# A two-layer encoder with split fp32 weights: three rounded weight tiles, a token's own term as a sum by ones, and two more operations on ScalarE

## The chip, the cores and the metric

The kernel runs on one core of a Trainium2 chip. The core has five engines that run their own instruction streams and meet at semaphores: TensorE (PE), VectorE (DVE), ScalarE (ACT), GpSimd (POOL) and SyncE (SP), which issues the transfers. The metric is the device time of one execution in microseconds (us).

## The reference

Two layers of the same form follow one another; x is 256 tokens by 2048 channels, fp32. Each layer projects the normalized x with one wide matrix, runs three token mixers (A: dilated window attention; B: windowed attention with a sink; C: a gated recurrence in both directions), projects each, mixes them by gates, projects once more and adds the normalized result to x.

```python
for layer in range(DEPTH):
    xn = rms_norm(x, pre_norm[layer])
    proj = xn @ w_in[layer]                       # 2048 x 18944
    ya = dilated_attention(qa, ka, va) * silu(a_gate)
    ob, _ = banded_window_attention(qb, kb, vb, B_HALF_WINDOW, sink=sink_logits[layer])
    yb = ob * silu(b_gate)
    yc = hgrn2_bidirectional(c_q, c_ff, c_fb, c_i, c_gate, lb_all[layer], hgrn_norm[layer])
    g = sigmoid(merge)
    y = g[0] * (ya @ w_branch_a) + g[1] * (yb @ w_branch_b) + g[2] * (yc @ w_branch_c)
    out = y @ w_out[layer]
    x = x + rms_norm(out, post_norm[layer])

# the recurrence of mixer C, per head and direction, f in (0, 1) by channel:
#   log_f = logaddexp(log lb, log1p(-lb) + log_sigmoid(z)),  k = (1 - lb) * sigmoid(-z)
#   S_t = diag(f_t) S_(t-1) + k_t v_t^T,   o_t = S_t^T silu(q_t)
```

## The kernel before, in words

**Products.** Every product with a weight is done in three: x and the weight are each split into a part rounded to fp32r (hi) and the rest (lo), and PE adds x_hi·w_hi, x_lo·w_hi and x_hi·w_lo. The weights come in tiles of 1 MB (128x2048, four blocks of 128 rows by 512 columns). A step uses one tile: 16 matmuls 128x512 with w_hi (`hi_pass`) and 8 with w_lo (`lo_pass`), for the two halves of 128 tokens. There are NSTEPS = 184 steps in a layer, 368 in all, and nearly all of PE's time is these. A chunk is 512 columns of a product; its steps stand one after the other, and two PSUM accumulators alternate between chunks. `end_of` gives the step in which a chunk ends.

**Feeding.** SP issues the tile g into one of four landing buffers (`raw`) as soon as step g-4 is done. In step s, right after step s-1 is done, ACT rounds tile s+1 into one of two `w_hi` buffers (`hi`), and then DVE (columns 0 to 1280) and POOL (the rest) subtract it in place (`lo`), which gives w_lo. Those three stand first in each engine's stream of the step; what else the step has for the engine comes behind it. At the seam between the layers, the second step's tile is rounded and subtracted in pieces, half of it by DVE, so that PE can begin on a piece.

**The order of the rest** is written out by step number. The sorter is a small permutation that turns the tokens' norms into another order; after step 4 (APART_AT) PE multiplies it with those norms (L1248, side<-small,wide). The step behind needs them to evacuate its accumulator. DVE makes the sorter (L1009) behind the lower bounds of the forget gates (L892 to L905), POOL makes the inverse norms; both from ACT's sums of squares (L639).

**The recurrence** works on four units of two heads each, a unit every 15 steps: unit u begins at step REC[u] = 80, 95, 110, 125. With d = s - REC[u]: at d=2 DVE forms exponents RX and PI and clips a sum (L1035 to L1040), at d=3 ACT takes two exponentials (L816, L817), at d=4 DVE takes a max (L1044), scales q (L1047) and adds the two keys (L1048), at d=5 ACT takes the logarithm (L822, behind the load of its function table), at d=6 DVE combines (L1054). From d=7 on there are eight levels (0 to 7): POOL scans the logarithms (L595 to L598), ACT takes the decays (L834, L836), DVE multiplies q with a decay (L1074, `mixed`) and PE makes the 128x128 products of a level (side<-arena, a burst of four fp32 products, eight records) in the following step. PE's burst stands between `hi_pass` and `lo_pass` of its step. The burst at step REC[u]+7 is l=-1: a token's own term, keys(-1) with q, of which only the diagonal remains; levels 0 to 7 overwrite the rest of it by masks (L1067, L1070).

**The end of a layer.** y, the mixed sum, is turned into the layout that PE needs in four quarters (`turns`), three by DVE in blocks of 32x32 (STREAM_TRANSPOSE), the last by eight PE transposes (L1470). Then 16 steps make the four chunks of the output.

```python
TURN_B = [UNITS[-1] + 6, UNITS[-1] + 8]
REC = [TURN_B[1] + 2 + 15 * u for u in range(4)]
FIRST_LEVEL = 7
```

## Time and profile before

| what | value |
|---|---|
| median of 3 runs | 2173.27 us (2173.22 to 2173.32) |
| profiled execution, own time | 2173.16 us |
| its span | 2171.3 us, at a granted clock of 0.999 |
| PE busy | 2162.0 us |
| DVE busy | 1479.4 us |
| POOL busy | 1287.3 us |
| ACT busy | 1063.6 us |

PE is busy for nearly the whole span and its stream is the bulk of the chain that ended last. The times of the engines' timeline below are us from the start of the span; the second number is what the instructions of the row took together, and a bracket gives the idle time ahead of it and what ended it. Consecutive instructions of an engine overlap by about 0.1, so distances between starts are what an instruction costs.

### The profile page before, as it was taken

To read this page: it belongs to the slowest core of one execution; us is meant where nothing else is said; L and a number is where in the kernel's file an instruction comes from. 1 tells how busy PE (TensorE), PEld (TensorE's weight loads), DVE (VectorE), ACT (ScalarE), POOL (GpSimd) and SP (SyncE) were. 2 spreads that over 40 slices of the span, in tenths; PEclk is the share of its full clock that TensorE was granted. 3 is DMA by queue.
4 is the path that set the end of the run, shared out by engine and by line. 5 is a ranking of instruction groups with operands and counts; after the bars stand their busy time and mean duration, and the time that the engine had idled before them with its cause. 6 is when DMAs were issued, how large, how long until landed. Compare 5 with 4: busy or idle time off the path is not lost.

```text
span 2171.3 us, 25793 instructions
## 1 busy us (share of the span) xinstructions
PE 2162.0 (100%) x10094; PEld 1807.8 (83%) x10094; DVE 1479.4 (68%) x2131; ACT 1063.6 (49%) x1042; POOL 1287.3 (59%) x583
## 2 busy tenths in 40 slices
PE   9999999999999999999999999999999999999998
PEld 7888888888888888888878888888888888888887
DVE  7872789878656785554378637898796566865633
ACT  5434344546556554434454434345466566544443
POOL 4455544446685767666544555444576857676664
PEclk9999999999999999999999999999999999999999
DMA  8555455355444444655555554454444444546554
GB/s 322 193 193 193 172 175 184 146 176 184 167 172 176 174 175 174 252 193 187 186 213 195 192 193 175 168 181 150 181 176 175 174 174 165 185 170 250 193 186 151
DMA packets 59752, 403.66 MB, mean 186 GB/s; under 512 B 6768, under 2 KB 6896, under 8 KB 12272
## 3 DMA queue, kind: packets, MB, share of 16 engines
q1 hardware_dynamic: 59488, 401.49, 51.4%
q8 instruction: 81, 1.33, 0.2%
q10 hardware_dynamic: 144, 0.52, 0.1%
q14 instruction: 39, 0.32, 0.1%
HBM read 397.80 MB, written 4.19 MB: 185 GB/s over the span
## 4 chain that ended last, share of the span: by engine, by line
PE 98%; DMA 1%; ACT 0%; issue 0%; POOL 0%; DVE 0%; DVEq 0%; POOLq 0%; ACTq 0%
PE acc L1248 91%; PE side L1248 6%; DMA raw<-w_stream 1%; PE side L1423 0%; ACT w_hi L468 0%; PE side L413 0%; ACT xT_hi L422 0%; DVE w_lo L471 0%; POOL w_lo L471 0%; PE side L1470 0%; DVE arena L886 0%; POOL small L569 0%; ACT stage L634 0%; DVEq L483 0%; ACT w_hi L678 0%
## 5 line engine op out<-in xcount | busy, mean ns | idle before, releaser
L471 POOL TENSOR_TENSOR w_lo<-raw,w_hi 128x768 fp32r<-128x768 f32 x367 | 1064.1, 2899 | 848.9 <-ACT w_hi L468 837.9
L468 ACT ACTIVATE w_hi<-raw 128x2048 fp32r<-128x2048 f32 x365 | 699.1, 1915 | 983.9 <-PE acc L1248 976.4
L471 DVE TENSOR_TENSOR w_lo<-raw,w_hi 128x1280 fp32r<-128x1280 f32 (+1 forms) x373 | 585.8, 1572 | 595.3 <-ACT w_hi L468 592.9
L1248 PE MATMUL acc<-w_hi,xT_hi 128*128 128x512 f32 x2112 | 654.4, 393 | 0.7 <-ACT w_hi L468 0.7
L1248 PE MATMUL acc<-w_hi,xT_lo 128*128 128x512 f32 x2112 | 647.8, 389 | 0.0
L1248 PE MATMUL acc<-w_lo,xT_hi 128*128 128x512 f32 x2112 | 528.3, 392 | 0.3 <-DVE w_lo L471 0.2
L1248 PEld LDWEIGHTS acc<-w_hi,xT_lo 128*128 128x128 f32 x2112 | 396.5, 188 | 83.5 <-DVE xT_lo L432 0.2
L1248 PEld LDWEIGHTS acc<-w_hi,xT_hi 128*128 128x128 f32 x2112 | 392.5, 188 | 80.4 <-ACT w_hi L468 1.6
L1248 PEld LDWEIGHTS acc<-w_lo,xT_hi 128*128 128x128 f32 x2112 | 392.2, 188 | 79.8 <-DVE w_lo L471 1.2
L923 DVE STREAM_TRANSPOSE arena<-stage 32x256 f32<-32x256 f32 (+1 forms) x480 | 204.9, 427 | 7.1
L1248 PEld LDWEIGHTS side<-arena 128*128 128x128 f32 x864 | 118.6, 191 | 9.9
L1248 PE MATMUL side<-arena 128*128 128x128 f32 (+1 forms) x864 | 123.7, 286 | 0.0
L923 DVE STREAM_TRANSPOSE arena<-arena 32x256 f32<-32x256 f32 x192 | 83.7, 436 | 3.3 <-DVE bT_lo L1153 0.5
L1248 PE MATMUL acc<-w_hi,yT_hi 128*128 128x512 f32 x256 | 81.6, 390 | 0.0
L1248 PE MATMUL acc<-w_hi,yT_lo 128*128 128x512 f32 x256 | 81.4, 389 | 0.0
L932 DVE STREAM_TRANSPOSE wide<-wide 32x128 f32<-32x128 f32 x256 | 77.5, 303 | 4.1
L1248 PE MATMUL acc<-w_hi,xP_hi 128*128 128x512 f32 x256 | 79.0, 390 | 0.0
L1248 PE MATMUL acc<-w_hi,xP_lo 128*128 128x512 f32 x256 | 78.8, 389 | 0.0
L595 POOL TENSOR_TENSOR arena<-arena 128x256 f32<-128x256 f32 x56 | 70.6, 1261 | 13.3 <-ACT arena L836 13.3
L598 POOL TENSOR_TENSOR arena<-arena 128x512 f32<-128x512 f32 x56 | 74.0, 1321 | 4.4
L645 ACT ACTIVATE stage<-acc,small 128x512 f32<-128x512 f32 (+1 forms) x108 | 66.8, 669 | 14.3 <-DVE arena L923 14.1
L1074 DVE TENSOR_TENSOR arena<-arena 128x512 f32<-128x512 f32 x64 | 56.8, 888 | 17.0 <-ACT arena L836 17.0
(151 smaller groups left out, 1908.2 us busy)
## 6 DMA issues: line engine op xcount, KB each, us to landing
raw<-w_stream SPq DMA_DIRECT2D x366, 1024.0 KB, 4.8
x_out<-arena SPq DMA_DIRECT2D x16, 256.0 KB, 2.6
arena<-x_turned_in SPq DMA_DIRECT2D x4, 514.0 KB, 7.4
arena<-x_in SPq DMA_DIRECT2D x2, 1024.0 KB, 14.6
arena<-x_in SPq DMA_DIRECT2D x4, 512.0 KB, 5.7
wide<-post_in SPq DMA_DIRECT2D x2, 1024.0 KB, 7.0
arena<-x_out SPq DMA_DIRECT2D x4, 512.0 KB, 5.7
raw<-w_stream SPq DMA_DIRECT2D x3, 512.0 KB, 7.1
```

The costliest lines, as they stand in the source:

```text
L468: return act.activation(w_hi[:, g % 2, :], raw[:, g % LANDING, :], ACT.Copy)
L471: return eng.tensor_tensor(w_lo[:, g % LANDING, cols], raw[:, g % LANDING, cols], w_hi[:, g % 2, cols].bitcast(F32), ALU.subtract)
L595: pool.tensor_tensor(rf_lo, rf_lo, pf_up[:, :, L - 1:L].broadcast_to([P, n, L]), ALU.subtract)
L598: pool.tensor_tensor(grown, grown, crossed(PI, L, 511, l, step=0), ALU.add).then_inc(S.scanned, 1)
L645: ins = act.activation(dst[:, m], src[:, m], func, scale=scale[:, m:m + 1])
L923: ins = dve.transpose(dst[ch].rearrange("p h (m t) -> p m h t", m=MT)[:, :, :, pos], src[pos].rearrange("p m (h d) -> p m h d", d=HD)[:, : ...
L932: ins = dve.transpose(by_tile(probsT_a[b][keys_])[:, :, queries], by_tile(scores_a[b][queries])[:, :, keys_])
L1074: dve.tensor_tensor(EQ[:, 3], q, EQ[:, 0], ALU.mult).then_inc(S.mixed, 1)
L1248: return pe.matmul(out, a, b, start=start, stop=stop)
```

## The change

1. `w_hi` has three buffers (ROUNDED) in place of two, and rounding and subtraction in step s are those of tile s+2. The pieces at the seam go. `ropes` moves into the shared arena.
2. At the start, SP issues weights(3) ahead of x's first half, and x's second half, the masks and the masks of the levels each one tile later; ACT rounds a tile between the two sums of squares. DVE's and POOL's subtraction of one more tile stands ahead of lower bounds, sorter and norms.
3. The chunks out0 and out1 are done by their first three steps each, and then the last of each. y's last quarter is turned by DVE, as the others, and out0 is evacuated a step later.
4. l=-1: DVE multiplies the summed keys with q, ACT rounds the product (`products_hi`), DVE takes the rest (`products_lo`), and PE adds over the 128 channels by two fp32r products with a matrix of ones. Every row of the result is the same; the diagonal is cut out by a product with the identity where it was copied before.
5. ACT does the clip (as a Relu) and the scaling of q, at d=3.

```diff
+ROUNDED = 3
+STEPS[STEP_OF[OUT0]:STEP_OF[OUT0 + 2]] = [(OUT0 + i, q) for i in range(2) for q in range(3)] + [(OUT0, 3), (OUT0 + 1, 3)]
...
-            return act.activation(w_hi[:, g % 2, :], raw[:, g % LANDING, :], ACT.Copy)
+            return act.activation(w_hi[:, g % ROUNDED, :], raw[:, g % LANDING, :], ACT.Copy)
...
+                weights(3)
                 x_of(0)
-                weights(3)
-                x_of(1)
...
-                    if g >= 2:
-
-                        act.wait_ge(pe_step, g - 1)
+                    if g >= ROUNDED:
+                        act.wait_ge(pe_step, g - ROUNDED + 1)
                     w_hi_of(act, g).then_inc(hi_ready, 1)
...
                                 act.activation(EQ[:, 0:2], RX, ACT.Exp, scale=-1.0).then_inc(S.rec_exp, 1)
+                                act.activation(rec_views(u)[1], PI, ACT.Relu, bias=neg_ln_tiny, scale=-1.0)
+                                for h in range(2):
+                                    v = rec_views(u)[0][:, h * T:(h + 1) * T]
+                                    ins = act.activation(v, v, ACT.Copy, scale=one_lb[:, head + h:head + h + 1])
+                                ins.then_inc(S.q_scaled, 1)
                             if d == 5:
+                                act.wait_ge(S.paired, u + 1)
+                                if u:
+                                    act.wait_ge(S.grams, (LEVELS + 1) * (u - 1) + 1)
+                                act.activation(products_hi, EQ[:, 1], ACT.Copy).then_inc(S.pair_hi, 1)
                                 act.wait_ge(S.rec_prep, 2 * u + 2)
...
-                        if s < NSTEPS - 1:
-                            lo(layer * NSTEPS + s + 1)
+                        if s < NSTEPS - 1 and layer * NSTEPS + s + 2 < TOTAL:
+                            lo(layer * NSTEPS + s + 2)
                         if s == 3:
                             lower_bounds()
...
-                                link(ins)
-                                dve.tensor_scalar(z, PI, LN_TINY, 0.0, ALU.add, ALU.min).then_inc(S.rec_prep, 1)
+                                ins.then_inc(S.rec_prep, 1)
                             if d == 4:
...
-                                for h in range(2):
-                                    cols = slice(h * T, (h + 1) * T)
-                                    dve.tensor_scalar(q[:, cols], q[:, cols], one_lb[:, head + h:head + h + 1], None, ALU.mult)
-                                dve.tensor_tensor(keys(-1), EQ[:, 0], EQ[:, 1], ALU.add).then_inc(S.mixed, 1)
+                                link(dve.tensor_tensor(keys(-1), EQ[:, 0], EQ[:, 1], ALU.add))
+                                dve.wait_ge(S.q_scaled, u + 1)
+                                dve.tensor_tensor(keys(-1), keys(-1), q, ALU.mult).then_inc(S.paired, 1)
+                            if d == 5:
+                                dve.wait_ge(S.pair_hi, u + 1)
+                                dve.tensor_tensor(products_lo, keys(-1), products_hi.bitcast(F32),
+                                                  ALU.subtract).then_inc(S.pair_lo, 1)
...
-                                    ins = dve.tensor_copy(S_diag, src)
+                                    ins = dve.tensor_tensor(S_diag, ident[:, None, :].broadcast_to([P, 4, P]), src, ALU.mult)
...
+                        if l < 0:
+
+                            pe.wait_ge(S.pair_hi, u + 1)
+                            mm(dst, ones[:, :], products_hi, stop=False)
+                            pe.wait_ge(S.pair_lo, u + 1)
+                            mm(dst, ones[:, :], products_lo, start=False).then_inc(S.grams, 1)
+                            continue
+                        pe.wait_ge(S.mixed, LEVELS * u + l + 1)
...
-                        if n is not None and n not in BY_BLOCKS:
-                            _, src, blocks, _, _, _, ps = turns[n]
-
-                            pe.wait_ge(S.summed, 8)
-                            pe.wait_ge(S.rec_y, 4)
-                            for i in range(blocks):
-                                for m in range(MT):
-                                    ins = pe.transpose(ps[:, i * T + m * P:i * T + (m + 1) * P],
-                                                       src[:, m, i * P:(i + 1) * P], ident)
-                            ins.then_inc(S.branch_turned, 1)
```

ACT's order in unit 1 of the first layer, from the exponentials to the first decays, before: L816 and L817 are the exponentials, L468 the rounding of a tile, L645 the evacuation of an accumulator, L822 the logarithm, L834 the first decay.

```order
L816 ACT_TABLE_LOAD
L816 ACTIVATE arena<-arena 128x1024
L817 ACTIVATE arena<-arena 128x1024
L468 ACTIVATE w_hi<-raw 128x2048 x2
L645 ACTIVATE arena<-acc,small 128x512 x2
L822 ACT_TABLE_LOAD
L822 ACTIVATE arena<-arena,lbs 128x2x256 x2
L468 ACTIVATE w_hi<-raw 128x2048 x2
L834 ACT_TABLE_LOAD
L834 ACTIVATE arena<-arena 128x2x256
```

The same place with the change; L818 and L819 are the exponentials, L821 the Relu, L824 the scaling of q, L830 the rounding of the pair's product, L834 the logarithm, L846 the first decay.

```order
L818 ACT_TABLE_LOAD
L818 ACTIVATE arena<-arena 128x1024
L819 ACTIVATE arena<-arena 128x1024
L821 ACTIVATE arena<-arena,small 128x2x512
L824 ACTIVATE arena<-arena,lbs 128x256 x2
L471 ACTIVATE w_hi<-raw 128x2048 x2
L649 ACTIVATE arena<-acc,small 128x512 x2
L830 ACTIVATE products_hi<-arena 128x512
L834 ACT_TABLE_LOAD
L834 ACTIVATE arena<-arena,lbs 128x2x256 x2
L471 ACTIVATE w_hi<-raw 128x2048 x2
L846 ACT_TABLE_LOAD
```

Three scalings or clips more stand in front of a tile's rounding, and the rounding of the pair's product, which waits for DVE, stands in front of the logarithm.

DVE's order in the same unit before, from the clip (L1040) to level 0's product (L1074); L471 is the subtraction of a tile, L1067 the copy of l=-1.

```order
L1040 TENSOR_SCALAR arena<-arena 128x2x512
L471 TENSOR_TENSOR w_lo<-raw,w_hi 128x1280 x2
L1044 TENSOR_SCALAR arena<-arena 128x1024
L1047 TENSOR_SCALAR arena<-arena,lbs 128x256 x2
L1048 TENSOR_TENSOR arena<-arena 128x512
L471 TENSOR_TENSOR w_lo<-raw,w_hi 128x1280 x2
L1054 SCALAR_TENSOR_TENSOR arena<-arena,lbs 128x2x256 x2
L1183 SCALAR_TENSOR_TENSOR arena<-arena,acc 128x1024
L471 TENSOR_TENSOR w_lo<-raw,w_hi 128x1280
L1067 COPY arena<-side 128x512
L1074 TENSOR_TENSOR arena<-arena 128x512
```

With the change; L474 is the subtraction of a tile, L1061 the max, L1062 the sum of the keys, L1064 the product with q, L1067 the rest of it, L1074 the combination behind the logarithm, L1094 level 0's product.

```order
L474 TENSOR_TENSOR w_lo<-raw,w_hi 128x1280 x2
L1061 TENSOR_SCALAR arena<-arena 128x1024
L1062 TENSOR_TENSOR arena<-arena 128x512
L1064 TENSOR_TENSOR arena<-arena 128x512
L474 TENSOR_TENSOR w_lo<-raw,w_hi 128x1280
L1067 TENSOR_TENSOR products_lo<-arena,products_hi 128x512
L474 TENSOR_TENSOR w_lo<-raw,w_hi 128x1280
L1074 SCALAR_TENSOR_TENSOR arena<-arena,lbs 128x2x256 x2
L1203 SCALAR_TENSOR_TENSOR arena<-arena,acc 128x1024
L474 TENSOR_TENSOR w_lo<-raw,w_hi 128x1280
L1087 TENSOR_TENSOR arena<-const,side 128x512
L1094 TENSOR_TENSOR arena<-arena 128x512
```

The clip and the scaling of q are gone, and a product and a subtraction with two operands each are new; the subtraction of a tile now stands between the sum and the combination in two parts, around L1067.

SP's order at the start before, from the constants on; L487 is a tile, L493 half of x, L525 and L526 the masks.

```order
L510 DMA const<-const_in 128x256
L493 DMA arena<-x_in 128x2048
L487 DMA raw<-w_stream 128x2048
L493 DMA arena<-x_in 128x2048
L487 DMA raw<-w_stream 128x2048
L525 DMA arena<-masks_in 128x1536
L526 DMA arena<-lmasks_in 128x896
L487 DMA raw<-w_stream 128x2048 x146
```

With the change; L490 is a tile, L496 half of x, L528 and L530 the masks.

```order
L513 DMA const<-const_in 128x256
L490 DMA raw<-w_stream 128x2048
L496 DMA arena<-x_in 128x2048
L490 DMA raw<-w_stream 128x2048
L496 DMA arena<-x_in 128x2048
L490 DMA raw<-w_stream 128x2048
L528 DMA arena<-masks_in 128x1536
L490 DMA raw<-w_stream 128x2048
L530 DMA arena<-lmasks_in 128x896
L490 DMA raw<-w_stream 128x2048 x144
```

A tile stands ahead of each half of x and of each of the two masks that came right behind a tile or each other.

## Rows read from the trace of the kernel before

**Rows 1.** the chain that ended last, by engine (page, part 4)
```profile
PE 98%; DMA 1%; ACT 0%; issue 0%; POOL 0%; DVE 0%; DVEq 0%; POOLq 0%; ACTq 0%
```

**Rows 2.** PE's waits: for what, us in total, times, longest
```profile
PE acc L1248 <- ACT w_hi L468: 0.7, 3, 0.2
```

**Rows 3.** timeline of PE, step 87: start, us, line, tiles, count, idle before
```profile
...
517.56 0.61 PE L1248 MATMUL acc<-w_hi,xT_lo 128*128 128x512 f32 x2
518.02 1.05 PE L1248 MATMUL side<-arena 128*128 128x128 f32 x8
518.82 2.07 PE L1248 MATMUL acc<-w_lo,xT_hi 128*128 128x512 f32 x8
520.74 0.62 PE L1248 MATMUL acc<-w_hi,xT_hi 128*128 128x512 f32 x2
```

**Rows 4.** timeline of PE, y's last quarter
```profile
...
1005.75 1.03 PE L1470 MATMUL side<-const,arena 128*128 128x128 f32 x8
...
```

**Rows 5.** timeline of PE, the start
```profile
...
28.94 0.73 PE L1248 MATMUL acc<-w_hi,xT_hi 128*128 128x512 f32 x2 [0.24 <-ACT w_hi L468]
...
34.51 0.57 PE L1248 MATMUL side<-small,wide 128*128 128x4 f32 x4
35.32 0.73 PE L1248 MATMUL acc<-w_hi,xT_hi 128*128 128x512 f32 x2 [0.24 <-ACT w_hi L468]
...
```

**Rows 6.** timeline of ACT, the start
```profile
20.97 1.92 ACT L468 ACTIVATE w_hi<-raw 128x2048 fp32r<-128x2048 f32 x1 [3.10 <-DMA raw<-w_stream]
23.44 1.92 ACT L639 ACTIVATE wide<-arena 128x2048 f32<-128x2048 f32 x1 [0.55 <-DMA arena<-x_in]
...
26.97 1.92 ACT L468 ACTIVATE w_hi<-raw 128x2048 fp32r<-128x2048 f32 x1 [1.52 <-DMA raw<-w_stream]
...
```

**Rows 7.** timeline of DVE, the start
```profile
28.99 3.17 DVE L471 TENSOR_TENSOR w_lo<-raw,w_hi 128x1280 fp32r<-128x1280 f32 x1 [4.58 <-ACT w_hi L468]
...
33.99 0.36 DVE L1009 COPY wide<-const 128x128 f32<-128x128 f32 x2
```

**Rows 8.** timeline of PE, the seam and step 188's end
```profile
1089.12 1.67 PE L1248 MATMUL acc<-w_lo,xT_hi 128*128 128x512 f32 x4 [0.24 <-DVE w_lo L471]
1090.72 1.32 PE L413 MATMUL side<-const,arena 128*128 128x128 f32 x8
...
1115.90 0.50 PE L1248 MATMUL side<-small,wide 128*128 128x4 f32 x4
...
```

**Rows 9.** timeline of ACT, the seam
```profile
...
1107.10 1.90 ACT L639 ACTIVATE wide<-arena 128x2048 f32<-128x2048 f32 x1
...
```

**Rows 10.** timeline of ACT, recurrence unit 1
```profile
590.03 1.06 ACT L816 ACTIVATE arena<-arena 128x1024 f32<-128x1024 f32 x1 [2.36 <-DVE arena L1040]
...
598.41 1.28 ACT L822 ACT_TABLE_LOAD   x1
599.71 1.52 ACT L822 ACTIVATE arena<-arena,lbs 128x512 f32<-128x512 f32 x2
...
```

**Rows 11.** timeline of DVE, recurrence unit 1
```profile
593.87 1.49 DVE L471 TENSOR_TENSOR w_lo<-raw,w_hi 128x1280 fp32r<-128x1280 f32 x1 [2.48 <-ACT w_hi L468]
595.28 2.35 DVE L1044 TENSOR_SCALAR arena<-arena 128x1024 f32<-128x1024 f32 x1
...
604.48 3.00 DVE L1054 SCALAR_TENSOR_TENSOR arena<-arena,lbs 128x512 f32<-128x512 f32 x2
...
611.91 0.74 DVE L1074 TENSOR_TENSOR arena<-arena 128x512 f32<-128x512 f32 x1
```

**Rows 12.** timeline of POOL, recurrence unit 1
```profile
597.32 2.00 POOL L471 TENSOR_TENSOR w_lo<-raw,w_hi 128x768 fp32r<-128x768 f32 x1 [0.25 <-ACT w_hi L468]
```

**Rows 13.** timeline of PE, recurrence unit 1
```profile
...
615.92 1.05 PE L1248 MATMUL side<-arena 128*128 128x128 f32 x8
...
```

**Rows 14.** timeline of DVE, recurrence unit 3
```profile
...
804.03 0.71 DVE L1074 TENSOR_TENSOR arena<-arena 128x512 f32<-128x512 f32 x1
```

**Rows 15.** timeline of PE, recurrence unit 3
```profile
...
805.39 1.05 PE L1248 MATMUL side<-arena 128*128 128x128 f32 x8
...
```

More of the change, by code:

```diff
@@ L118 @@
 PART_AT = [10, 12, 14, 16]
-OUT0 = len(CHUNKS) - 4
 TOTAL = DEPTH * NSTEPS
@@ L1288, in lo_pass @@
                     c, q = STEPS[s]
-                    in_pieces = layer and s == 1
-                    if g and not in_pieces:
+                    if g:
                         pe.wait_ge(lo_dve, g)
@@ L1521, in stream_of @@
             parts += [t[25 + 4 * b + j], z[j]]
-    parts += list(tiles(w_out))
+    out = tiles(w_out)
+    parts += [out[0, :3], out[1, :3], out[0, 3:], out[1, 3:], out[2], out[3]]
     return np.concatenate(parts, 0).reshape(NSTEPS, P, TILE)
```

118 lines of the change are left out of this document (55 added, 63 removed).

## The prediction

> **What bounds the kernel now.** I read the chain of waits first: TensorE (PE) carries 98% of the span [rows 1], so only what PE executes, or waits for, counts. The list of PE's waits comes second: three short ones on the rounded weights, 0.7 us together [rows 2], so the span is PE's own instruction stream, at a granted clock of 0.999 of the 2.4 GHz level throughout. Third I read the timeline of PE around one gram burst, one y transpose, the start and the seam between the layers, and beside it those of ScalarE (ACT), VectorE (DVE) and GpSimd (POOL). What I look for there is the distance between the end of a feeder's work and the matmul that needs it; where it is small, a longer feeder chain becomes PE time. The profiled execution took 2173.16 us, 2171.3 of span and 1.86 around it; the median of the three runs is 2173.27, so the sum below starts from 2173.16 and needs no correction.
>
> **What PE loses: the own-term gram.** The four fp32 products of a unit's l=-1 are eight records; they hold PE for 518.82-518.02 = 0.80 us, and the eight matmuls behind them take 520.74-518.82 = 1.92, where a pair of that stream takes 518.02-517.56 = 0.46 and eight 1.84: 0.08 more [rows 3]. So 0.88 to 0.90 goes. The two products with ones that come are 128x512 in fp32r, as the stream's own pair: 0.45. Gain 0.45 per unit, four units, two layers: -3.6 (-2.8 if the 0.1 stays).
>
> **What PE loses: y's last quarter.** Eight records of 128x128 again, 1.03 busy against the gram's 1.05 [rows 3, 4], so the same 0.88, once a layer: -1.75. DVE turns this quarter now, in 16 block transposes over two steps, and splits it at the third for use at the sixth. The evacuation of the first output chunk moves a step, and PE's next use of that accumulator a step later still follows it. I cost both at nothing; DVE's emptier steps there are the cover, and without it half a microsecond per layer would come back.
>
> **The start.** PE waits three times behind ACT's rounding, 0.7 in all [rows 2], 0.24 of it at 28.94 and 0.24 at 35.32; the first pair behind each takes 0.73 instead of 0.61 [rows 3, 5]: 1.0 with that refill. With weights(3) ahead of x(0) and rounding two ahead these go. But the same reorder puts the fifth subtraction ahead of the sorter. ACT's rounding of tile 4 waited for its DMA until 26.97, that of x's first half until 23.44 [rows 6]; the queue delivers 1 MB in about 2.47 (20.97 to 23.44, the starts of two ACT instructions that a transfer released; an estimate from these), so in the new order tile 4 is there at about 23.4, x's second half at 27.0, tile 5 at 29.4. Its rounding takes 1.92, so DVE's fifth subtraction starts near 31.35 where before the fourth started at 28.99, with the same work behind it: bounds and sorter end at 33.99+0.36 = 34.35, 5.36 after [rows 7]. The sorter is ready at 36.7. PE is at its small matmuls at 34.51 less the two stalls ahead of them, 33.8, waits 2.9, needs another 0.45 for them (35.32-34.51 without the stall), and starts step 5 near 37.15, not 35.32: +1.8. Below: no wait, -1.0. Above: masks and tile 5 land in the other order, one more transfer, +2.5. I take +1.8, since DVE and POOL fall into the same lock after the subtraction as before. Queued behind PE's wait is only the stream; behind the waiting sorter, nothing.
>
> **The seam.** Before, PE waits 0.24 at 1089.12 and then spends 1.60 on four matmuls that cost 0.91 [rows 8]: 0.93, with 0.17 of refill in front I count 1.1 that whole rounded tiles remove. The later part is as at the start: ACT's second square begins at 1107.10, 1.90 long [rows 9], the rounding of tile 189 follows it (1.92), all 1.1 earlier: DVE starts at 1109.8, the sorter ends 5.36 later at 1115.2; PE wants it at 1115.90-1.1 = 1114.8 [rows 8]. +0.35, net -0.75 (-1.1 to 0).
>
> **The recurrence.** Here the edit lengthens a chain that ends in a gram. I replay unit 1 from its rows. DVE loses the clip that released ACT's exponentials (L1040 in the row at 590.03), which I price at 0.6, the nearest row being the 0.74 of a product with two inputs [rows 10, 11]; so the two run from 589.4 to 591.4, each about as long as the first, 1.06. Then ACT adds the Relu (1.06, as an exponential of that shape) and two scalings of 128x256; the rows hold 1.06 for 1024 columns and 1.52 for two of 512, so I bound one by 0.4 and 0.6. The next rounding ends at 595.0 to 595.4, and DVE's and POOL's subtractions start there instead of 593.9. DVE's max right behind its subtraction stood 2.35, to 597.63, until POOL was through with its own and took up the next at 597.32 [rows 11, 12]: 3.76 from the start of DVE's subtraction to the end of the max. So the max ends at 598.8. POOL's next subtraction is waiting by then and takes 2.0 (as at 597.32); only behind it come the sum by DVE and the product with q, 0.65 each (0.74 with 0.1 of overlap), to 602.1. The pair's rounding (half a Relu's 1.06) stands on ACT ahead of the logarithm, which waited for the max alone before: table load (1.28) and logarithm (1.52, overlapped by 0.1) end at 605.4, not 601.23 [rows 10]. That is 4.2 later. The next rounding (1.92) and subtraction (1.49) follow, then DVE's two L1054 instructions, 1.5 by the 0.74 of such a shape and 3.00 as at 604.48: they end at 610.3 to 611.8 instead of 607.48. The rest up to the end of level 0's product keeps its length (to 612.65): the product ends at 615.5 to 617.0. PE wants it at 615.92 less the 0.45 saved ahead, 615.47 [rows 11, 13]. Stall: 0 to 1.6, and I allow 2.0.
>
> Unit 0 has the same instructions in the same order and gets 0 to 2.5 (four turned blocks of DVE more between them). Unit 2 has more room and gets 0 to 1. Unit 3 is the tight one: its level 1 product ends at 804.74 for a gram at 805.39 [rows 14, 15], 0.65 ahead, of which the 0.45 saved takes all but 0.2; its chain is late by 1.3 (ACT's added work alone) to 4.2 (as in unit 1): 1.1 to 4.0. Per layer 1.1 to 9.5, twice that 2.2 to 19, middle 10.6. Below nothing it can't go, since no step of this chain is earlier but by the clip. I take the middle, because unit 1's replay lies in the middle of its own bounds.
>
> What makes it so long is the lock in [rows 11, 12]: an instruction of about 0.6 that stands 2.35. The Trainium skill, SBUF — State Buffer, section "Who interferes with whom", says that DVE and GpSimd share a port pair that one holds for a whole instruction, and that a DVE instruction with two SBUF inputs contends for it; the trace agrees with its 2.35. By that rule the new product and the subtraction of its rounded part contend, while the masked copy from PSUM with one SBUF input does not. Without the lock, the max and the product would be done about 3.8 sooner, the stalls would vanish and the sum would be the first rival's.
>
> **The sum.** -3.6 -1.75 +1.8 -0.75 = -4.3; with the stalls +6.3: 2173.16+6.3 = 2179.5.
>
> **The rivals.**
> 1. The chain is absorbed. If the POOL subtraction doesn't get in between max and sum, the logarithm is 2.0 sooner and units 0 to 2 lose nothing; if unit 3 then has its 1.3 at most, two layers lose 2 at most or nothing. For it: rounding now runs two steps ahead, so a subtraction that comes late stops nobody. Against it: POOL's tile is rounded by 597.0, ahead of the max's end at 598.8, and that order is the point that decides; the 2.35 of [rows 11] is what such an order cost before. Time 2168.9 with no stall, 2166.1 with no wait for the sorter either.
> 2. Both about cancel: stalls of 1 per unit at half of the places, 4 to 6 over both layers, 2172 to 2175. For it: each unit's lower bound; against: unit 3's 0.65.
> 3. It gets worse than the middle: every unit at its upper bound, 19 us of stalls, 2187.9. The mechanism is POOL's subtraction going ahead of DVE's L1054 as well, which decides when the logarithm ends after the next rounding.
> 4. The extra buffer does nothing that shows, and neither do the reorders at start and seam, PE's list of waits before being 0.7 long: then the saved 5.35 is all there is, 2167.8. Little speaks for the seam's part in that; it lies in the first rival's range.
>
> **How the numbers follow.** A measurement of this kernel can tell 0.2% from no change, 4.35 us. Forecast, slower by over that (2177.6 to 2188): 0.48, third rival included, which alone has 0.08. Cancelled, within 2168.9 to 2177.6: 0.27, of which most is the second rival. Faster (2164 to 2168.9; the first and fourth): 0.25. The sides are near because the replay's ends are. The range leaves out the best 1 in 10 and the worst 1 in 10: 2166 to 2187; the forecast's own is 2177.6 to 2187.
>
> **What would show it.** In the profile after: the gram with ones as two 128x512 records in step 87 and no transposes of y at L1470 (right if the burst is gone); PE's waits list with a wait on sorter or rstd of about 3 after step 4 (wrong if PE's small matmuls start unhindered); waits of PE on the level products in units 0, 1 and 3, 1 to 4 each; ACT's logarithm in unit 1 ending 4 later against its step. If the list of waits shows no entry for the level products, the forecast falls and the first rival holds.

## The result: slower by 0.8%, at 2190.2 us

The changed kernel takes 2190.19 us (median of 6 runs, 2188.99 to 2191.92) against 2173.40 before: a ratio of 1.0078, interval 1.0067 to 1.0089, 16.8 us slower. The forecast had the side, but only 6.3 us of it, and its range ended at 2187.0. The profiled execution, which the rows after the change are from, took 2191.92, the longest of the six, with a span of 2190.0 at a mean granted clock of 0.995, where it was 0.999.

The list of PE's waits after (for what, us in total, times, longest) stands against the three of 0.2 in [rows 2]:

```profile
PE side L1264 <- DVE arena L1094: 13.9, 8, 2.6
PE side L1264 <- DVE wide L1027: 3.3, 1, 3.3
```

PE waits eight times for a level's product by DVE (L1094), 13.9 us together, and once 3.3 us for the sorter (L1027). The waits for rounded tiles that ACT makes are gone.

**What PE lost is as forecast.** The timeline of PE at unit 1's l=-1: the two products with ones stand where a burst like that of [rows 3] stood. They cost 617.84-617.37 = 0.47 instead of 0.80, and the eight matmuls behind take 2.00 instead of 2.07.

```profile
617.37 0.39 PE L1264 MATMUL side<-products_hi,ones 128*128 128x512 f32 x1
617.60 0.40 PE L1264 MATMUL side<-products_lo,ones 128*128 128x512 f32 x1
617.84 2.00 PE L1264 MATMUL acc<-w_lo,xT_hi 128*128 128x512 f32 x8
```

By the starts of the 368 steps in both traces, every step with such a burst is 0.40 shorter (8 times, 3.2 us), and the step that held y's transposes 0.80 (twice, 1.6). The seam gives 1.39 back, and the four matmuls ahead of the transposes take 0.91 now, without the wait and the 1.60 of [rows 8]; the sorter of the second layer costs 0.35 of that again. PE's timeline after, at the seam:

```profile
1099.92 1.07 PE L1264 MATMUL acc<-w_lo,xT_hi 128*128 128x512 f32 x4
1100.83 1.03 PE L416 MATMUL side<-const,arena 128*128 128x128 f32 x8
```

**The start costs twice.** Timelines of DVE and of PE after: the fifth subtraction starts at 31.41 and the sorter ends at 36.39+0.36 = 36.75, so PE stands from 33.62 to 36.90 and begins step 5 at 37.74, not 35.32 [rows 5, 7]. DVE first:

```profile
31.41 3.16 DVE L474 TENSOR_TENSOR w_lo<-raw,w_hi 128x1280 fp32r<-128x1280 f32 x1 [4.67 <-ACT w_hi L471]
...
36.39 0.36 DVE L1027 COPY wide<-const 128x128 f32<-128x128 f32 x2
```

PE at the same place:

```profile
36.90 0.98 PE L1264 MATMUL side<-small,wide 128*128 128x4 f32 x4 [3.28 <-DVE wide L1027]
37.74 1.20 PE L1264 MATMUL acc<-w_hi,xT_hi 128*128 128x512 f32 x2
38.74 1.05 PE L1264 MATMUL acc<-w_hi,xT_lo 128*128 128x512 f32 x2
```

The forecast had the sorter at 36.7 and step 5 at 37.15. But the four small matmuls take 37.74-36.90 = 0.84, where 0.45 was forecast, and then a pair of matmuls takes 38.74-37.74 = 1.00 where the stream's pair takes 0.46 [rows 3]. The view by windows (us from:to, width, then PE, PEld, DVE, ACT and POOL busy, PE's granted clock, DMA share, GB/s) shows why: the granted clock is 0.50, its 1.2 GHz level, for five microseconds behind the wait, and back at 2.4 GHz after.

```profile
37.70:42.50 4.80, 4.80 (x12) 3.82 (x13) 3.31 (x4) 2.92 (x3) 4.75 (x2) 0.50 0.15 61
42.50:45.50 3.00, 3.00 (x14) 2.43 (x13) 2.53 (x4) 0.00 (x0) 1.43 (x1) 0.99 0.00 0
811.00:814.30 3.30, 3.30 (x11) 2.64 (x11) 3.15 (x3) 1.25 (x2) 3.22 (x3) 0.55 0.00 0
```

Step 5 takes 7.80 us instead of 5.58, another 2.2 on top of the wait. The last row is the same thing behind unit 3's level 0 burst:

```profile
809.90 1.46 PE L1264 MATMUL side<-arena 128*128 128x128 f32 x8 [2.57 <-DVE arena L1094]
811.01 3.44 PE L1264 MATMUL acc<-w_lo,xT_hi 128*128 128x512 f32 x8
```

PE waits 2.57, and the eight matmuls behind take 3.44 (2.07 in [rows 3]). In the second layer the clock falls at the same place, for longer: the eight matmuls take 3.76 there.

**The recurrence.** Between the starts of steps, unit 0 loses 3.6 us in each layer (levels 0 and 2), unit 1 1.5, unit 2 nothing, unit 3 4.4 and 5.8 with the slow stretches: 20.5 together. Unit 0's two waits on PE's timeline, at levels 0 and 2 of the first layer:

```profile
530.70 1.16 PE L1264 MATMUL side<-arena 128*128 128x128 f32 x8 [1.99 <-DVE arena L1094]
544.77 1.13 PE L1264 MATMUL side<-arena 128*128 128x128 f32 x8 [1.08 <-DVE arena L1094]
```

Timelines of ACT, DVE, POOL and PE in unit 1, which answer to [rows 10 to 13]. ACT:

```profile
609.53 0.63 ACT L830 ACTIVATE products_hi<-arena 128x512 fp32r<-128x512 f32 x1 [3.34 <-DVE arena L1064]
...
611.47 1.52 ACT L834 ACTIVATE arena<-arena,lbs 128x512 f32<-128x512 f32 x2
612.90 3.70 ACT L471 ACTIVATE w_hi<-raw 128x2048 fp32r<-128x2048 f32 x2
```

DVE:

```profile
604.18 2.35 DVE L1061 TENSOR_SCALAR arena<-arena 128x1024 f32<-128x1024 f32 x1
606.44 2.32 DVE L1062 TENSOR_TENSOR arena<-arena 128x512 f32<-128x512 f32 x1
...
616.24 4.58 DVE L1074 SCALAR_TENSOR_TENSOR arena<-arena,lbs 128x512 f32<-128x512 f32 x2
```

POOL:

```profile
602.81 5.41 POOL L474 TENSOR_TENSOR w_lo<-raw,w_hi 128x768 fp32r<-128x768 f32 x2 [6.32 <-ACT w_hi L471]
614.88 5.39 POOL L474 TENSOR_TENSOR w_lo<-raw,w_hi 128x768 fp32r<-128x768 f32 x2 [6.66 <-ACT w_hi L471]
```

PE, level 0's burst:

```profile
624.75 1.13 PE L1264 MATMUL side<-arena 128*128 128x128 f32 x8 [1.28 <-DVE arena L1094]
```

The max stands 2.35 as before; the sum behind it stands 2.32 of its own, beside POOL, which goes on to its second tile at once (5.41 for two). The product is done behind it, ACT has waited 3.34 for it at 609.53, and the logarithm ends at 613.0. The new part is what follows: ACT has two tiles to round by then and does them in one go (612.90, 3.70), so POOL again has two subtractions in a row (614.88, 5.39), and DVE's combination (L1074) is caught by both: 4.58, where it took 3.00 [rows 11]. PE waits 1.28 at the end. By the views of one line (count: minimum/median/maximum in ns, first and last start) that is the rule now. Before:

```profile
L1054 DVE SCALAR_TENSOR_TENSOR arena<-arena,lbs x16: 739/746/2334, 514.8 to 1870.8; 128x512 f32<-128x512 f32 x16
```

And after:

```profile
L1074 DVE SCALAR_TENSOR_TENSOR arena<-arena,lbs x16: 740/2330/2345, 522.9 to 1887.3; 128x512 f32<-128x512 f32 x16
```

The median of the combination's instructions went from 746 to 2330 ns: 6 of the 16 stood 2.33 before, 14 after. Unit 0's two take 3.00 now, those of the other three units about 4.6.

### The profile page after: what moved, and what is told of

Same layout as the page of the kernel before. It is cut to its first block, busy times and chain, and to the rows that moved or that the text cites. A ratio compares the mean times of both kernels' runs of the same rounds, so it can differ in the third digit from the quotient of the medians.

```text
span 2190.0 us, 25730 instructions
## 1 busy us (share of the span) xinstructions
PE 2163.8 (99%) x10030; PEld 1806.6 (82%) x10030; DVE 1535.8 (70%) x2153; ACT 1082.8 (49%) x1074; POOL 1284.9 (59%) x584
## 4 chain that ended last, share of the span: by engine, by line
PE 86%; DVE 6%; ACT 4%; issue 3%; DMA 1%; DVEq 0%; POOLq 0%; POOL 0%; ACTq 0%
PE acc L1264 79%; PE side L1264 6%; ACT w_hi L471 1%; DVE w_lo L474 1%; DVE arena L1074 1%; DMA raw<-w_stream 1%; DVE arena L945 1%; DVE arena L1061 1%; DVE arena L1055 1%; DVE arena L1062 0%; DVE arena L1053 0%; PE side L1436 0%; ACT arena L834 0%; DVE arena L1064 0%; DVE arena L1094 0%
## 5 line engine op out<-in xcount | busy, mean ns | idle before, releaser
L474 POOL TENSOR_TENSOR w_lo<-raw,w_hi 128x768 fp32r<-128x768 f32 x367 | 1049.2, 2860 | 843.2 <-ACT w_hi L471 832.3
L471 ACT ACTIVATE w_hi<-raw 128x2048 fp32r<-128x2048 f32 x366 | 700.6, 1915 | 862.9 <-PE acc L1264 834.1
L474 DVE TENSOR_TENSOR w_lo<-raw,w_hi 128x1280 fp32r<-128x1280 f32 (+1 forms) x371 | 595.5, 1606 | 562.5 <-ACT w_hi L471 559.8
L1264 PEld LDWEIGHTS side<-arena 128*128 128x128 f32 x800 | 110.7, 193 | 25.7 <-issue 5.9
L1264 PE MATMUL side<-arena 128*128 128x128 f32 (+1 forms) x800 | 117.2, 290 | 13.9 <-DVE arena L1094 13.9
L945 DVE STREAM_TRANSPOSE arena<-arena 32x256 f32<-32x256 f32 x224 | 97.6, 436 | 3.3
L846 ACT ACTIVATE arena<-arena 128x512 f32<-128x512 f32 x64 | 41.2, 643 | 117.7 <-POOL arena L603 101.6
L603 POOL TENSOR_TENSOR arena<-arena 128x512 f32<-128x512 f32 x56 | 89.3, 1595 | 4.4
L1094 DVE TENSOR_TENSOR arena<-arena 128x512 f32<-128x512 f32 x64 | 71.9, 1123 | 28.3 <-ACT arena L849 28.3
```

Of the source, the lines that this page charges most:

```text
L471: return act.activation(w_hi[:, g % ROUNDED, :], raw[:, g % LANDING, :], ACT.Copy)
L474: return eng.tensor_tensor(w_lo[:, g % LANDING, cols], raw[:, g % LANDING, cols], w_hi[:, g % ROUNDED, cols].bitcast(F32), ALU.subtract)
L603: pool.tensor_tensor(grown, grown, crossed(PI, L, 511, l, step=0), ALU.add).then_inc(S.scanned, 1)
L846: act.activation(crossed(keys(l), 0, L, l), crossed(RX, 0, 512 + L, l), ACT.Exp, scale=-1.0)
L945: ins = dve.transpose(dst[ch].rearrange("p h (m t) -> p m h t", m=MT)[:, :, :, pos], src[pos].rearrange("p m (h d) -> p m h d", d=HD)[:, : ...
L1094: dve.tensor_tensor(EQ[:, 3], q, EQ[:, 0], ALU.mult).then_inc(S.mixed, 1)
```

## The experiments

Theory A: the pair's instructions stand in the queues of ACT and DVE ahead of the logarithm and the combination, and make the chain late. B: ACT's clip and scaling do. C: rounding two steps ahead piles up subtractions whatever the recurrence does. S: the sorter is late for the tile in front of it. K: the clock falls because PE stood idle. D and E came from the results. All times are medians; the ratios are to the kernel before.

**pair_after.** ACT's two parts at d=5 exchanged:

```diff
-                                act.wait_ge(S.paired, u + 1)
...
-                                act.activation(products_hi, EQ[:, 1], ACT.Copy).then_inc(S.pair_hi, 1)
                                 act.wait_ge(S.rec_prep, 2 * u + 2)
...
+                                act.wait_ge(S.paired, u + 1)
...
+                                act.activation(products_hi, EQ[:, 1], ACT.Copy).then_inc(S.pair_hi, 1)
```

Expected: 

> The changed kernel with one exchange on ACT at d=5: the logarithm first, the rounding of the pair's product behind it. Theory A (the logarithm's wait for the pair's product is what makes the chain of the recurrence late): in unit 1 the logarithm ends 3 to 4 us sooner than 612.9, PE's waits on the level products fall from 13.9 us to under 3, the clock no longer falls in unit 3, and the time is 2170 to 2174. Theory B (ACT's added clip and scaling at d=3 make it late): the logarithm gains little, the waits stay above 7, and the time stays above 2180. The wait of 3.3 us for the sorter and the slow step behind it stay as they are under both.

Measured: 2180.79 (1.0035, 1.0022 to 1.0048), 9.4 less than the change. In unit 1 the logarithm ends at 609.4, 3.6 sooner, as A has it. PE's waits on the level products, for what, total, times, longest:

```profile
PE side L1264 <- DVE arena L1094: 4.6, 4, 1.9
```

Units 1 and 2 wait no more and unit 3 loses 0.7, but unit 0 still loses 3.7 in each layer: a wait of 1.87 at level 0 (1.99 in the changed kernel) and a slow stretch behind it, at a granted clock of 0.50. Its level 2, which waited 1.08 in the changed kernel, doesn't wait behind the slow stretch. DVE's timeline there:

```profile
517.60 2.34 DVE L1067 TENSOR_TENSOR products_lo<-arena,products_hi 128x512 fp32r<-128x512 f32 x1
...
521.77 2.80 DVE L474 TENSOR_TENSOR w_lo<-raw,w_hi 128x1280 fp32r<-128x1280 f32 x1
524.49 1.40 DVE L1074 SCALAR_TENSOR_TENSOR arena<-arena,lbs 128x512 f32<-128x512 f32 x2
```

The logarithm was done at 513.5, but the combination begins at 524.49, behind the pair's rest (2.34, caught by POOL) and a subtraction (2.80, caught too). So ACT's order is the cause in units 1 and 3, and hardly matters in unit 0. The waits, 4.6, lie between the two theories' numbers; the time is far from A's and just over B's 2180.

**clip_dve.** The Relu and both scalings go from ACT; DVE clips at d=2 and scales ahead of the keys' sum, as in the kernel before:

```diff
-                                act.activation(rec_views(u)[1], PI, ACT.Relu, bias=neg_ln_tiny, scale=-1.0)
...
+                                    dve.tensor_scalar(q[:, cols], q[:, cols], one_lb[:, head + h:head + h + 1], None, ALU.mult)
                                 link(dve.tensor_tensor(keys(-1), EQ[:, 0], EQ[:, 1], ALU.add))
```

Expected: 

> The changed kernel with the clip and the scaling of q back on DVE, where they were before; the pair's product and its place stay. Theory B: the waits on the level products are gone but for 2 to 3 us, 2171 to 2175. Theory A: ACT's rounding at d=4 comes about 2 us sooner, but DVE's scaling stands in front of the pair's product and catches POOL's subtraction again, so the logarithm still waits; waits of 8 to 14 us stay and the time is 2180 to 2190.

Measured: 2186.76 (1.0063, 1.0048 to 1.0078), 3.4 less than the change:

```profile
PE side L1261 <- DVE arena L1091: 11.6, 9, 2.5
```

As A has it: the waits go from 13.9 to 11.6 only. B's part is there, but small: the 3.4.

**sorter_first.** Bounds, sorter and norms in front of tile 5, on three engines; on DVE:

```diff
-                        if s < NSTEPS - 1 and layer * NSTEPS + s + 2 < TOTAL:
-                            lo(layer * NSTEPS + s + 2)
                         if s == 3:
                             lower_bounds()
...
+                        if s < NSTEPS - 1 and layer * NSTEPS + s + 2 < TOTAL:
+                            lo(layer * NSTEPS + s + 2)
```

Expected: 

> The changed kernel with lower bounds, sorter and norms in front of the fifth tile's rounding and subtraction on ACT, DVE and POOL, in both layers. Theory S (the sorter is late because a tile stands in front of it, and the slow step behind it comes from PE's wait): no wait after step 4, step 5 starts near 34.2 instead of 37.7 and takes 5.5 instead of 7.8, so step 6 starts near 39.9 instead of 45.6; with 0.4 at the second layer the time is 2184 to 2185. Rival: what is moved behind is late in its turn, the fifth tile's subtraction, and PE waits for it instead: step 6 not before 43, time 2188 or more.

Measured: 2183.30 (1.0048, 1.0033 to 1.0063), 6.9 less. The entry for the sorter is gone from the list of waits. PE's timeline, the small matmuls and the first pairs of steps 5 and 6:

```profile
33.25 0.50 PE L1265 MATMUL side<-small,wide 128*128 128x4 f32 x4
33.62 0.72 PE L1265 MATMUL acc<-w_hi,xT_hi 128*128 128x512 f32 x2
...
39.20 0.62 PE L1265 MATMUL acc<-w_hi,xT_hi 128*128 128x512 f32 x2
```

Step 5 takes 5.58. Theory S holds, with both of its halves, and is worth 0.7 more than its 2184.

**keep_clock.** Matmuls of zeros where PE would stand idle:

```diff
+                            if layer == 0:
+                                for _ in range(14):
+                                    mm(side[1][:, 512:512 + P], warm[:, :], warm[:, :])
                             pe.wait_ge(S.x_rstd_ready, 1)
...
+                        if u == 3 and l == 0:
+                            for _ in range(11):
+                                mm(side[1][:, 512:512 + P], warm[:, :], warm[:, :])
                         pe.wait_ge(S.mixed, LEVELS * u + l + 1)
```

Expected: 

> The changed kernel with matmuls of zeros in place of idleness: 14 fp32 products 128x128 in front of PE's wait for the sorter in the first layer, and 11 in front of unit 3's level 0 burst, written where nothing reads them. They fill about 3.1 and 2.5 us at 0.112 per record. Theory K (the granted clock falls because PE stood idle): step 5 still starts near 37.7, but takes 5.5 instead of 7.8, and the bursts behind unit 3's level 0 stay at 0.227 per matmul: 2.2 + 1.5 + 3.0 less, time 2183 to 2184. Rival (the slow matmuls come from what else happens there, such as the transfers or the subtractions): the matmuls stay at 0.427 for some 4 us, and the time stays at 2190.

Measured: 2186.79 (1.0062, 1.0046 to 1.0079), 3.4 less. The window behind the sorter (columns as above):

```profile
37.50:42.50 5.00, 5.00 (x25) 4.16 (x25) 3.08 (x3) 3.38 (x4) 4.50 (x2) 1.00 0.15 59
```

PE at the start, in keep_clock:

```profile
33.70 3.29 PE L1264 MATMUL side<-warm 128*128 128x128 f32 x28
37.15 0.58 PE L1264 MATMUL side<-small,wide 128*128 128x4 f32 x4 [0.16 <-DVE wide L1027]
37.59 0.71 PE L1264 MATMUL acc<-w_hi,xT_hi 128*128 128x512 f32 x2
```

PE in unit 3, levels 0 and 1:

```profile
807.66 1.16 PE L1264 MATMUL side<-arena 128*128 128x128 f32 x8
808.57 2.09 PE L1264 MATMUL acc<-w_lo,xT_hi 128*128 128x512 f32 x8
...
815.06 1.13 PE L1264 MATMUL side<-arena 128*128 128x128 f32 x8 [0.76 <-DVE arena L1094]
```

The clock stays at 1.00 with the same transfers and subtractions beside it, and step 5 takes 5.55. That settles K for the start. In unit 3 the matmuls keep their pace too (808.57, 2.09), but PE then meets level 1 early and waits 0.76: the slow stretch had hidden a wait that would have come anyway. In the first layer's unit 0 the clock fell this time, behind a wait of 1.96. By the medians half of the 6.7 expected came. Between the two profiled executions it is 4.9: by the starts of steps 2.6 at the start, 0.6 and 2.0 in unit 3 of the two layers, less 0.2 lost in unit 0.

Unit 0 shows the same hiding in every kernel that waits 1.86 to 1.99 at its level 0, those below included. Where the clock fell behind that wait, level 2 doesn't wait and the unit loses 3.7 to 3.9; where it didn't, level 2 waits 1.05 to 1.08 and the unit loses 3.6.

**own_fp32.** The own term by four fp32 products again, with ACT's clip and scaling kept:

```diff
-                                act.activation(products_hi, EQ[:, 1], ACT.Copy).then_inc(S.pair_hi, 1)
...
-                                dve.tensor_tensor(keys(-1), keys(-1), q, ALU.mult).then_inc(S.paired, 1)
+                                dve.tensor_tensor(keys(-1), EQ[:, 0], EQ[:, 1], ALU.add).then_inc(S.mixed, 1)
...
+                        qq = rec_views(u)[0] if l < 0 else EQ[:, 3]
```

Expected: 

> The changed kernel with the own-term gram as before: four fp32 products of the summed keys with q in PE, no product of the pair, no rounding of it on ACT, no rest of it on DVE; clip and scaling stay on ACT. Theory A (the pair's product, its rounding and its rest in front of the logarithm and of DVE's combination make the chain late): the waits on the level products fall from 13.9 us to under 2, the gram costs its 3.2 us again, the slow step at the start stays: 2172 to 2175. Theory B (ACT's clip and scaling): waits above 6 stay in units 0 and 3, above 2180. Theory C (rounding and subtraction two steps ahead pile up on POOL and DVE whatever the recurrence does): waits above 6 stay, above 2180.

Measured: 2174.20 (1.0004, 0.9995 to 1.0013). The whole list of waits but for the one ahead of the first matmul:

```profile
PE side L1254 <- DVE wide L1022: 3.2, 1, 3.2
...
PE acc L1254 <- DVE w_hi L977: 0.4, 1, 0.4
```

Not one wait on a level product: A, against B and C. The burst costs 0.4 more eight times, and the time falls by 16.

**old_rec.** The edits of own_fp32, clip_dve and sorter_first together.

Expected: 

> The changed kernel with the whole recurrence as before (fp32 own term, clip and scaling on DVE) and with lower bounds, sorter and norms in front of the fifth tile: what stays of the change is the third rounded tile, the order of SP, the end of the layer and y's last quarter. Theories A and B: no wait of PE on the level products, and step 6 some 1.7 us earlier than in the kernel before, y 1.6 less, the seam 1.5 to 3 less: 2167 to 2169. Theory C: waits on the level products in units 0 and 3 stay, above 2172.

Measured: 2168.11 (0.9976, 0.9967 to 0.9986): faster than the kernel before by 5.1. In the list of PE's waits only this stands beside the one ahead of the first matmul:

```profile
PE acc L1252 <- DVE w_hi L972: 0.5, 1, 0.5
```

The third tile, SP's order and y's last quarter on DVE are worth the 5.1 once the sorter stands ahead of the fifth tile (by the starts of steps 1.5 at the start, 1.6 at y and 1.4 at the seam), and rounding two ahead makes no wait on a level product: C falls.

**logs_early and logs_sorter.** pair_after with DVE's combination at d=5, alone and with sorter_first:

```diff
                             if d == 5:
-                                dve.wait_ge(S.pair_hi, u + 1)
-                                dve.tensor_tensor(products_lo, keys(-1), products_hi.bitcast(F32),
-                                                  ALU.subtract).then_inc(S.pair_lo, 1)
-                            if d == 6:
...
                                 ins.then_inc(S.logs_ready, 1)
+                            if d == 5:
+                                dve.wait_ge(S.pair_hi, u + 1)
+                                dve.tensor_tensor(products_lo, keys(-1), products_hi.bitcast(F32),
+                                                  ALU.subtract).then_inc(S.pair_lo, 1)
```

Expected of logs_early: 

> The exchange on ACT as in pair_after, and on DVE the combination behind the logarithm (L1074) moved from d=6 to d=5, ahead of the rest of the pair's product. Theory D (what is left in pair_after, 3.7 us in unit 0 of each layer, is DVE's queue: the rest of the pair's product and one more subtraction stand ahead of the combination): unit 0's combination ends 4 to 7 us sooner, its wait goes, and the time is 2172.5 to 2174.5, with the start's wait and slow step still in it. Rival (unit 0 is late for ACT's sake, by the 2 us of clip and scaling): over 2 us of unit 0's wait stay, 2177 or more.

Expected of logs_sorter: 

> logs_early with lower bounds, sorter and norms in front of the fifth tile, as in sorter_first. Under theories D and S the two gains add up, 6.9 us less than logs_early: 2165.5 to 2168, faster than the kernel before by 5 to 8 us. If the sorter's move shifts later work into the recurrence, less than 5 us less than logs_early.

Measured: 2178.63 (1.0024, 1.0015 to 1.0034) and 2172.41 (0.9996, 0.9987 to 1.0005). The sorter's part adds up (6.2 less); theory D's doesn't: level 0 of unit 0 waits 1.99 in both layers of logs_early, and its 2178.63 is what the rival expected. Whether ACT's clip and scaling are the reason, as the rival has it, is not shown by these two; pool_pair_dve below puts 1.0 us on them. DVE's timeline of unit 0 in logs_sorter:

```profile
501.76 1.49 DVE L474 TENSOR_TENSOR w_lo<-raw,w_hi 128x1280 fp32r<-128x1280 f32 x1 [4.32 <-ACT w_hi L471]
...
511.61 3.00 DVE L1071 SCALAR_TENSOR_TENSOR arena<-arena,lbs 128x512 f32<-128x512 f32 x2
...
523.10 1.70 DVE L1095 TENSOR_TENSOR arena<-arena 128x512 f32<-128x512 f32 x1
```

PE's, level 0's burst:

```profile
524.86 1.22 PE L1265 MATMUL side<-arena 128*128 128x128 f32 x8 [1.98 <-DVE arena L1095]
525.77 3.67 PE L1265 MATMUL acc<-w_lo,xT_hi 128*128 128x512 f32 x8
```

The combination is done at 514.6, 5.3 sooner against the step than in pair_after, and unit 0 still loses 3.8 here, with the clock down behind a wait of 1.98 (eight matmuls in 3.67). DVE has no gap from its subtraction at 501.76 to level 0's product at 524.80: 23.0 us of work, where the kernel before had 19.2 (501.90 to 521.10) and own_fp32 18.4. The pair's instructions, and the collisions that come with them, fill DVE. Moving the combination alone gains 2.2, and nothing of it in unit 0: what went are unit 3's waits of 0.4 in each layer, where the unit had lost 0.7, and in the two traces the slow step at the start (8.00 and 7.20).

**pool_pair and pool_pair_dve.** Sum, product and rest on POOL, with pair_after and sorter_first; the second has clip and scaling on DVE:

```diff
+                            if d == 4:
+                                pool.wait_ge(S.rec_exp, 5 * u + 4)
+                                link(pool.tensor_tensor(keys(-1), EQ[:, 0], EQ[:, 1], ALU.add))
+                                pool.wait_ge(S.q_scaled, u + 1)
+                                pool.tensor_tensor(keys(-1), keys(-1), rec_views(u)[0], ALU.mult).then_inc(S.paired, 1)
+                            if d == 5:
+                                pool.wait_ge(S.pair_hi, u + 1)
+                                pool.tensor_tensor(products_lo, keys(-1), products_hi.bitcast(F32),
+                                                   ALU.subtract).then_inc(S.pair_lo, 1)
```

Expected of pool_pair: 

> The changed kernel with sorter_first and the exchange on ACT of pair_after, and with the keys' sum, the pair's product and its rest on POOL (d=4 and d=5, behind POOL's subtraction) in DVE's place; the combination stays at d=6. Theory E (what was left in unit 0 in logs_early is DVE itself, busy without a gap for 23 us from its subtraction at d=4 to level 0's product, 4 us more than in the kernel before, by the pair's instructions and their collisions with POOL): DVE gives three instructions away, unit 0's wait goes, the gram's 3.2 us stay won, 2164.5 to 2166.5. Rival: POOL's three instructions, about 1.3 each, hold the port against DVE's max and combination, so DVE is as late as before: waits over 2 us per layer stay, 2169 or more.

Expected of pool_pair_dve: 

> pool_pair with the clip and the scaling of q back on DVE. Theory E: DVE is again 1.2 to 2.8 us busier in unit 0, but ACT's rounding comes 2 us sooner; no wait appears and the time is within 1 us of pool_pair. If ACT's 2 us were what still costs, it is faster than pool_pair by over 1 us; if DVE's load is at its limit, slower by over 1 us.

Measured: 2170.02 (0.9984, 0.9975 to 0.9993) and 2168.98 (0.9980, 0.9971 to 0.9989). In pool_pair:

```profile
PE side L1268 <- DVE arena L1098: 3.3, 6, 1.1
```

Level 0 of unit 0 waits 0.2 instead of 2, as E has it, but level 2 still 1.1, and unit 3 a little: the time lies above E's bound and is the rival's (2169 or more), though the rival's waits aren't reached (3.3 in two layers). Three instructions of DVE are gone, and its stretch in unit 0 is only 1.8 shorter (501.57 to 522.83); the combination there takes 4.59. pool_pair_dve is 1.04 faster, just over the bound that was set for ACT's 2 us still costing. Waits of 2.7 us stay in it, not none as E has it: 1.07 and 1.08 at level 2 of unit 0, the rest in unit 3.

**own_sorter.** The edits of own_fp32 and sorter_first together.

Expected: 

> own_fp32 (the own term by four fp32 products, clip and scaling on ACT) with sorter_first: the two gains add up, 6.4 us less than own_fp32, 2167.5 to 2168.5, as old_rec, since neither has a wait on a level product and ACT's clip then costs and gives nothing. If ACT's clip matters by itself, it differs from old_rec's 2168.1 by over 1 us.

Measured: 2168.03 (0.9977, 0.9967 to 0.9986), 0.1 from old_rec. ACT's clip and scaling, by themselves, cost and give nothing. This is the fastest kernel, with old_rec; neither has the pair.

**pool_pair_logs.** pool_pair_dve with the combination at d=5, as in logs_early.

Expected: 

> pool_pair_dve with DVE's combination behind the logarithm moved from d=6 to d=5, as in logs_early. What is left in pool_pair_dve is a wait of 1.3 in unit 0 (level 2) and 0.5 in unit 3 (level 1) of each layer. If they come from the combination standing behind one subtraction too many (4.6 us for its two instructions in unit 0 of pool_pair), the decays come 1.6 us sooner, the waits go and the time is 2165 to 2166, faster than own_sorter's 2168.0. Rival: level 2's wait comes from the work of the levels themselves (the chain from one level's product to the next over POOL's scans), and stays: 2168 to 2169.

Measured: 2174.80 (1.0008, 0.9999 to 1.0017), 5.8 slower than pool_pair_dve. It has more waits, not fewer:

```profile
PE side L1267 <- DVE arena L1097: 6.5, 5, 2.0
```

DVE in unit 0, level 0's product:

```profile
522.93 1.70 DVE L1097 TENSOR_TENSOR arena<-arena 128x512 f32<-128x512 f32 x1
```

POOL beside it:

```profile
517.77 1.34 POOL L610 TENSOR_TENSOR arena<-arena 128x256 f32<-128x256 f32 x1 [0.71 <-ACT arena L854]
...
521.16 2.92 POOL L474 TENSOR_TENSOR w_lo<-raw,w_hi 128x768 fp32r<-128x768 f32 x1
```

ACT's decays began at 516.45, 1.2 sooner than in pool_pair_dve, so POOL scanned sooner (517.77) and began its subtraction at 521.16, in front of level 0's product, which then stood 1.70 instead of 0.75 and ended at 524.63, 2.2 later than there. Being earlier turned the order of the two round, and level 0 of unit 0 waits 1.99 again in both layers. Both sides of the expectation fail.

## Why the prediction was wrong

- **The gram and y** (-3.6 and -1.75): measured -3.2 and -1.6. Right.
- **The start** (+1.8, a wait of 2.9): the wait was 3.28 and step 5 came +2.4 late; ACT took up tile 4, x's second half and tile 5 at 23.29, 26.94 and 29.38, as worked out. Right in mechanism. The step that failed is the end of it, where the sum goes on to "starts step 5 near 37.15" and from there at full pace: the small matmuls took 0.84 and not 0.45, and step 5 ran at the 1.2 GHz level and took 2.2 more. keep_clock, where these were 0.44 and nothing, shows that the idle time was the cause. A price for what PE does behind a wait stood nowhere in the working.
- **The seam** (-0.75): measured -1.39+0.35 = -1.04. Right.
- **The recurrence** (2.2 to 19, taken 10.6): measured 20.5, of which 13.9 are the waits, about 1.5 and 3.0 the slow matmuls behind unit 3 in the two layers, and 2.1 what eight waits cost beside their length (a step of units 0 and 1 lost 0.24 to 0.29 more than its wait). The mechanism was right, as own_fp32 and pair_after show: the pair's rounding ahead of the logarithm, the subtraction of POOL that gets between max and sum. Three sizes were wrong. The slow stretches and the 2.1 stood nowhere in the working. And unit 0, "0 to 2.5", waited 3.07 in each layer, for level 2 (1.08), which the replay did not follow, as well as level 0 (1.99). The other units' waits add up to their middles: 1.28 to 1.30 in unit 1, none in unit 2, 2.57 to 2.58 in unit 3, at level 0 and not at level 1. What makes level 2 of unit 0 late stays open: it waits 1.07 in pool_pair_dve too, where level 0 doesn't wait, and not in own_fp32.
- **The collision in unit 1.** "then DVE's two L1054 instructions, 1.5 by the 0.74 of such a shape and 3.00 as at 604.48" took the old collision as the worst. With the logarithm late, ACT rounds two tiles in one go, POOL subtracts two in a row, and those two instructions took 4.58. It did not move the sum: from their end to that of level 0's product it was 1.4 less than before, and the unit's wait lies within its 0 to 1.6.
- **The lock.** The prediction sets its 2.35 beside the rule for two SBUF inputs, but the max has one and an immediate. Instructions with two show it in their own rows: 2.32 for the sum in unit 1 and 2.33 for each half of the combination, against 0.68 to 0.75 alone; the product that reads PSUM (L1087) took 0.67 to 0.68 all eight times.
- **The share of ACT's clip and scaling**, which unit 3's lower end counted as 1.3 us of lateness, is nothing without the pair (own_sorter against old_rec), and 3.4 us with it (clip_dve).
- **The rivals.** The first fell; logs_sorter shows that even a logarithm that comes in time doesn't bring the stalls to nothing, since DVE's own load is the next bound. The third had the right side and named POOL's subtraction ahead of L1054; at 0.08 it was priced too low, and its 2187.9 lacked the clock. The second and the fourth fall with the 13.9 us of waits.

The miss in the profiled execution is 2191.92-2179.5 = 12.4: the slow stretches are 2.2+1.5+3.0 = 6.7 of it and 0.4 for the small matmuls, the waits on the level products and what they cost beside their length 13.9+2.1-10.6 = 5.4; the rest cancels. keep_clock got half of the 6.7 back by the medians, not all of it, so the slow stretches and the waits are not fully separate costs. Its 2186.79 lies just inside the stated range: with the clock held at these places the range would have held, but the kernel would still be 13.6 slower than before, not 6.3.

What stays open beside level 2 of unit 0: why the clock fell behind a wait of 1.98 in logs_sorter and not behind one of 1.99 in the changed kernel, and how much of the gram's 3.2 could be kept. The best version with the pair, pool_pair_dve, is 0.9 slower than the two without it: by the starts of steps it has the 3.2, and loses 2.7 at level 2 of unit 0 and 1.0 in unit 3.

## What to carry to other kernels

An instruction that PE is spared is paid for by the engines that prepare it: 0.4 us of PE here cost DVE two operations, ACT one and an order between them, and the chain had 0.65 us of room in unit 3 and 3.3 in unit 1 (612.65 to 615.92). Before such an exchange, add up the feeder's unbroken stretch of work up to the matmul (19.2 us here, 23.0 with the pair) and not only the new instructions' time, and count each operation of DVE with two operands in SBUF beside a busy POOL at its caught length (2.3 us), not at its own (0.7). And price a wait of PE of two to three microseconds with a slow stretch behind it (2.6 us behind the 3.28), and ask which later wait that stretch would hide.

## What the runs showed of the hardware

- PE's granted clock fell to 0.50, the 1.2 GHz level, behind waits of 3.28 and 2.57 us in the middle of a stream that was busy otherwise, and stayed at 1.00 when matmuls of zeros filled the same time (keep_clock). The length of the wait alone doesn't decide it: the clock fell behind 1.87 us in pair_after and not behind 2.58 in unit 3 of sorter_first's first layer. The Trainium skill, TensorE: Matmul & The Clock Gate, section "Why this matters for your kernels", warns of idle gaps of PE between bursts of matmuls for this reason; the trace agrees, but shows the fall behind gaps shorter than the one that the section names as well, and there the measurement decides.
- DVE's instructions get long beside POOL's subtraction. The max took 2.33 to 2.35 us in all eight units, before and after, always while a subtraction of POOL ran that had begun 1.4 us ahead of it. In unit 1 of the changed kernel the max, the sum behind it (2.32, 0.68 alone) and later both instructions of the combination (2.33 each, 0.74 alone) were caught.
- Moving a chain earlier can cost: in pool_pair_logs 1.2 us gained in the decays became 2.2 lost at the product.
